# Memory tokens and the sliding mask fetched during the convolution, and gate chunks taken ahead of the sliding queries' low parts

## The chip, the cores and the metric

The kernel runs on the 8 NeuronCores of one Trainium2 chip, one program on all of them. The time is that of the slowest core, in device microseconds. Each core computes its own 128 rows of the output; there is no exchange between cores. The slower cores of a run thus set the time, and the profile that is read below is that of the slowest one, core 6.

## The reference

One layer of a hybrid streaming encoder, on 1024 tokens of width 1024. A combined projection `u @ w_in` feeds three mixers and three gates; their sum goes through an output projection, then a cross-attention to 256 memory tokens, then a SwiGLU block.

```python
u = _rms(x, norm_mix[i])
(dq, dckv, iq, ik, iw, sq, sk, sv, zz, xbc, dt, gates) = _split_cols(u @ w_in[i], IN_SPLITS)
y_dsa = dsa_mixer(...) @ w_br_dsa[i]      # top-k sparse attention
y_swa = swa_mixer(...) @ w_br_swa[i]      # sliding window of two chunks (128 frames)
y_ssm = mamba2_mixer(...) @ w_br_ssm[i]   # causal convolution, chunked scan
merged = g[:, :, 0] * y_dsa + g[:, :, 1] * y_swa + g[:, :, 2] * y_ssm
x = x + merged @ w_out[i]
x = x + memory_cross_attention(_rms(x, norm_xa[i]), _rms(mem, norm_mem[i]), ...)
x = x + swiglu_ffn(_rms(x, norm_ffn[i]), ffn_w_gate_up[i], ffn_w_down[i])
```

## The kernel before, in words

**Weights as a stream.** All weights come in one host-ordered stream of 512 KB chunks (`wstream`), which SyncE's queue fetches into a ring of `N_RAW = 7` buffers `wraw`. Each fp32 chunk is split in two: ScalarE rounds it to `wH` (`round_chunks`, L1186), VectorE takes the low part `wL = wraw - wH` (`rest_chunks`, L1615). TensorE then does three products for each (`gemm`, L647: hi x hi, hi x low, low x hi). `wH` and `wL` are rings of `N_SPLIT = 5`. SyncE issues chunk c when the low part of chunk c-7 is done, ScalarE rounds chunk c when TensorE has used chunk c-5.

**Numbers of chunks.** A tile of 512 columns is 4 chunks. In the stretch of interest the stream is: `xbc` 18 to 29 (the convolution, one chunk each, some 12 us apart), `z` 30 to 37, `sq0` (sliding queries) 38 to 41, `sq1` 42 to 45, `gate2` 46 to 49, `gate3` 50 to 53, `gate0` 54 to 57, `gate1` 58 to 61.

**Order of the work.** Each engine runs a list that is written out by hand, in order, and waits on semaphores. Between the products of `sq1` and the sliding attention, VectorE has to produce in its written order: low parts of chunks; `dqs` (`other_half`, L1701); the sum of the sliding queries' squares (L1814); `sqs`, the sliding queries' low parts (L1701); `skl`, the keys' low parts (L1818); `memory_gain(0)` and `memory_gain(1)` (L1835), which take the transposed memory tokens out of the PSUM banks 4, 5 and 6, 7; then for each pair of heads `b_max(u)` (L1851, L1856). How far low parts run ahead is told by `rest_past(name, less)`: up to the end of the named tile, less so many, plus 4. TensorE does `b_scores(u)`, one chunk of `gate0` or `gate1`, the values of pair u-2 and the transposes of pair u-1 (`b_turn`, which waits for ScalarE's exponentials, L1407). It may write the score bank 4 only after `memory_gain(0)` and goes on at u = 2 only after `memory_gain(1)`.

**Transfers beside the stream.** `xv` holds the two 512 KB tiles of memory tokens, `bar` a 512 KB broadcast row that bars keys outside the sequence. GpSimd makes `swm`, the mask of the sliding window, out of the last 256 columns of `bar` (`sliding_mask`, L594 to L600). All three go through SyncE's queue, between chunks 43 and 45 of the stream. The whole of `bar` is read for the first time at L1870, behind the sliding attention.

Of the kernel before, what the change touches and what calls it, by code (L numbers as in the profile page):

```python
# [168 lines left out]
def build(nc, ap, out):  # L169
# [8 lines left out]
    with ctx:  # L178
# [3 lines left out]
        def sb(name, shape, dt=F32, stack=ctx):  # L182
            return stack.enter_context(nc.sbuf_tensor(name, shape, dt))
# [4 lines left out]
        pcol, rowp, live = sb("pcol", [P, P]), sb("rowp", [P, 4 * HEADS]), sb("live", [P, NB])  # L188
        small = sb("small", [P, 320])
        mL = sb("mL", [P, MT, KT, P], F32R)  # L190
        counted, steps = sb("counted", [P, S]), sb("steps", [P, 30], I32)
        wraw = sb("wraw", [P, N_RAW, WORDS])
# [46 lines left out]
        gates = sb("gates", [P, 3 * D], F32, g1)  # L239
        s_tok, swm = sb("s_tok", [P, D], F32, g1), sb("swm", [P, 2 * P], F32, g1)  # L240
        bar, scr = sb("bar", [P, S], F32, g1), sb("scr", [P, 512], F32, g1)
# [188 lines left out]
        def _(sp):  # L430
# [48 lines left out]
            for c in range(n_ctx + NB - 3, n_chunks):  # L479
                if c_ffn <= c < c_ffn + EARLY:  # L480
                    continue
                if c == n_ctx + NB:

                    sp.wait_ge(x_tr, NB)
                    sp.dma_start(sc[:, :], ap["bar"][0].partition_broadcast(P)).then_inc(s_bar, 16)
                if c == tiles["sq1"][0] + 1:

                    done(sp, f"xbc{XBC_ORDER[-1]}")
                    sp.dma_start(xv[:, 0, :], ap["mem"][0, 0:P, :]).then_inc(m_in, 16)
                if c == tiles["sq1"][0] + 2:  # L490
                    sp.dma_start(xv[:, 1, :], ap["mem"][0, P:2 * P, :]).then_inc(m_in, 16)
                if c == tiles["sq1"][0] + 3:
                    sp.dma_start(bar[:, :], ap["bar"][0].partition_broadcast(P)).then_inc(s_bar2, 16)
                if c == tiles["mem1"][0]:

                    sp.wait_ge(d_fin, 3)
                    sp.dma_start(xres[:, :], ap["x_win"][OWN]).then_inc(s_x, 16)
                chunk(c)
                if c_early <= c < c_early + EARLY:
                    chunk(c_ffn + c - c_early)  # L500
# [8 lines left out]
        def _(pool):  # L509
# [72 lines left out]
            def sliding_mask():  # L582
# [7 lines left out]
                for half in range(2):  # L590
                    pool.tensor_tensor(by_head[:, :, :, half * HD:(half + 1) * HD], skr,
                                       wide(by(sm_(N_SK, 4), 2), [P, 2, 2, HD]), ALU.mult).then_inc(qk_sc, 1)
                pool.wait_ge(s_bar2, 16)
                pool.memset(bar[0:CHUNK, S - CHUNK:S], BARRED).then_inc(masked, 1)  # L594
                pool.wait_ge(masked, 1)
                pool.tensor_copy(swm[:, :], bar[:, S - 2 * P:S]).then_inc(swm_s, 1)
                pool.wait_ge(swm_s, 1)
# [6 lines left out]
                pool.tensor_scalar(sm_(N_SQ, HEADS), sm_(N_SQ, HEADS), AT_SCALE, None, ALU.mult).then_inc(qk_sc, 1)  # L604
                pool.tensor_scalar(sm_(N_Q, HEADS), sm_(N_Q, HEADS), AT_SCALE, None, ALU.mult).then_inc(qk_sc, 1)

            def memory_rest(m):
# [12 lines left out]
            def own_skip():  # L620
# [5 lines left out]
            besides = {tiles[f"xbc{XBC_ORDER[2]}"][0]: own_norms, tiles[f"xbc{XBC_ORDER[4]}"][0]: own_scaled, tiles[f"xbc{XBC_ORDER[4]}"][0] + 1: threshold,  # L626
                       tiles["z0"][0]: sliding_mask, tiles["swa0"][0]: own_x, tiles["dsa0"][0]: own_skip, c_sparse + N_SPLIT + 2: lambda: memory_rest(0), c_sparse + N_SPLIT + 4: lambda: memory_rest(1)}
            for c in range(n_chunks):
# [9 lines left out]
        def _(pe):  # L638
# [239 lines left out]
            turn_row(banks(6), s_tok).then_inc(p_t, 1)  # L878
            pe.wait_ge(m_in, 16 * MT)
            pe.wait_ge(p_lo, 1)  # L880
            turn_row(banks(4), xv[:, 0, :]).then_inc(m_tr, 1)
            pe.wait_ge(qk_sc, 2)
# [3 lines left out]
            pe.wait_ge(p_lo, 5)  # L886
            turn_row(banks(6), xv[:, 1, :]).then_inc(m_tr, 1)

# [285 lines left out]
        def _(act):  # L1174
# [284 lines left out]
            for u in range(HEADS + 1):  # L1459
# [9 lines left out]
                if u in (2, 4):  # L1469

                    m = u // 2 - 1
                    act.wait_ge(b_s, PAIRS)
                    act.wait_ge(m_g, MT)
                    act.wait_ge(m_in, 16 * MT)
                    act.wait_ge(tk_val, 8)
                    act.activation(counted[:, :], xv[:, m, :], ACT.Square, accum_out=sm_(MSS + m)).then_inc(m_ss, 1)
                    act.activation(flat(mH[:, m, :, :]), mem_g[:, m, :], ACT.Copy).then_inc(m_hi, 1)
# [126 lines left out]
        def _(dve):  # L1604
# [223 lines left out]
            rest_past("sq1")  # L1828
            rest_past("gate2", 2)
            dve.wait_ge(p_hi, 3)  # L1830
# [6 lines left out]

            rest_past("gate2")
            key_rest(4, flat(skh[:, :, :]), flat(skl[:, :, :]), ps[:, 2, :], SK)
            memory_gain(0)  # L1840
            rest_past("gate3")
            memory_gain(1)

# [14 lines left out]
            dve.wait_ge(swm_s, 3)  # L1859
            dve.wait_ge(qk_sc, 5)  # L1860
            for u in range(PAIRS):
                b_max(u)
                rest_chunks(c_sliding + u + AHEAD)

# [323 lines left out]
```

## Time and profile before

| | |
|---|---|
| median of 3 runs | 638.39 us (637.16 to 639.01) |
| profiled execution, own time | 637.87 us |
| its span on the slowest core (core 6) | 636.0 us, so 1.87 us lie around it |
| TensorE, VectorE, ScalarE busy on that core | 94%, 72%, 65% |
| chain that ended last | TensorE 72%, VectorE 15%, DMA 5%, ScalarE 4% |

### The profile page before, as it was taken

Reading aid. Unit: us, or ns where it says so; the run is one execution under the profiler, and the core shown is the slowest. Engines: PE = TensorE matmul, PEld = TensorE weight load, DVE = VectorE, ACT = ScalarE, POOL = GpSimd, SP = SyncE. Lnnn points to the kernel's source line nnn. Section 1 sums busy time; section 2 is a strip of 40 time slices with the busy share of each in tenths; the row PEclk is TensorE's granted clock in tenths of the full one; section 3 lists DMA queues with packets and bytes.
Section 4 is the critical chain, followed back from the end, with each engine's and each line's share of the span. In section 5 each row is a group of like instructions: output and inputs, shape, how many; then the busy total and the mean of one; then the engine's idle time right before and its main releaser. Section 6 shows DMA issues by size and latency. Waiting matters only on the chain.

```text
span 636.0 us, 8420 instructions; the slowest of 8 cores (628.2 to 636.0 us)
## 1 busy us (share of the span) xinstructions
PE 600.1 (94%) x3167; PEld 507.3 (80%) x3167; DVE 457.7 (72%) x531; ACT 414.3 (65%) x589; POOL 65.3 (10%) x168
## 2 busy tenths in 40 slices
PE   7989999999999999769989999999999989999996
PEld 6989987888888888559788888787867777788885
DVE  3785788543545597797757664799798848899994
ACT  5775565877756257848666554668565536988882
POOL 3111351232211001000021001000000000000000
PEclk9989999999999999998979999999999999999999
DMA  8844663211011039975222330467999846999970
GB/s 237 286 133 111 199 198 92 75 60 40 33 34 44 27 107 267 323 239 167 92 94 100 100 131 3 145 215 250 316 280 338 298 178 220 322 340 319 326 289 33
DMA packets 31704, 112.29 MB, mean 177 GB/s; under 512 B 3760, under 2 KB 4144, under 8 KB 31664
## 3 DMA queue, kind: packets, MB, share of 16 engines
q1 hardware_dynamic: 31664, 111.76, 54.8%
q8 instruction: 25, 0.41, 0.3%
q14 instruction: 15, 0.12, 0.1%
HBM read 111.22 MB, written 0.52 MB: 176 GB/s over the span
## 4 chain that ended last, share of the span: by engine, by line
PE 72%; DVE 15%; DMA 5%; ACT 4%; issue 3%; SPq 0%; DVEq 0%; ACTq 0%
PE ps L647 22%; DVE wL L1615 7%; PE ps L672 6%; PE ps L826 6%; PE ps L827 6%; PE ps L828 6%; PE ps L987 4%; DMA wraw<-in_wstream 3%; PE ps L692 2%; PE ps L694 2%; PE ps L693 2%; PE ps L1157 2%; PE ps L1159 2%; PE ps L1158 2%; PE ps L850 1%
## 5 line engine op out<-in xcount | busy, mean ns | idle before, releaser
L1615 DVE TENSOR_TENSOR wL<-wraw,wH 128x1024 fp32r<-128x1024 f32 x145 | 177.5, 1255 | 16.2 <-ACT wH L1186 13.7
L1186 ACT ACTIVATE wH<-wraw 128x1024 fp32r<-128x1024 f32 x151 | 155.6, 1053 | 30.3 <-PE ps L647 13.4
L1781 DVE SCALAR_TENSOR_TENSOR acc<-ps,pcol,acc 128x1023 f32<-128x1023 f32 (+5 forms) x36 | 41.3, 1148 | 59.4 <-ACT acc L1288 58.6
L826 PE MATMUL ps<-uH,wH 128*128 128x512 f32 x160 | 64.2, 401 | 0.6 <-DVE sc L1730 0.6
L828 PE MATMUL ps<-uH,wL 128*128 128x512 f32 x160 | 63.3, 395 | 0.0
L827 PE MATMUL ps<-uL,wH 128*128 128x512 f32 x160 | 63.2, 395 | 0.0
L647 PE MATMUL ps<-wH,a0H 128*128 128x512 f32 x128 | 53.0, 414 | 8.6 <-DVE wL L1615 8.0
L647 PE MATMUL ps<-wH,a1H 128*128 128x512 f32 (+1 forms) x144 | 56.7, 394 | 2.2 <-ACT xv L1545 0.8
L1615 DVE TENSOR_TENSOR wL<-wffn,wH 128x1024 fp32r<-128x1024 f32 x45 | 52.8, 1221 | 5.5 <-ACT wH L1186 4.1
L647 PE MATMUL ps<-wH,a1L 128*128 128x512 f32 (+1 forms) x144 | 55.3, 384 | 0.0
L647 PE MATMUL ps<-wL,a1H 128*128 128x512 f32 (+1 forms) x144 | 55.3, 384 | 0.0
L647 PE MATMUL ps<-wH,a0L 128*128 128x512 f32 x128 | 52.2, 408 | 0.0
L647 PE MATMUL ps<-wL,a0H 128*128 128x512 f32 x128 | 52.0, 406 | 0.0
L1186 ACT ACTIVATE wH<-wffn 128x1024 fp32r<-128x1024 f32 x45 | 46.5, 1058 | 8.1 <-PE ps L647 4.8
L987 PEld LDWEIGHTS ps<-kvt,pT 128*128 128x128 f32 x256 | 38.6, 197 | 10.3 <-ACT pT L1450 6.6
L1329 ACT ACTIVATE counted<-sc,small 128x1024 f32<-128x1024 f32 x31 | 38.3, 1235 | 5.8 <-POOL small L572 5.6
L987 PE MATMUL ps<-kvt,pT 128*128 128x64 f32 x256 | 36.9, 270 | 3.9 <-ACT pT L1450 2.5
L647 PEld LDWEIGHTS ps<-wH,a0H 128*128 128x128 f32 x128 | 24.4, 191 | 15.8 <-DVE wL L1615 8.3
L826 PEld LDWEIGHTS ps<-uH,wH 128*128 128x128 f32 x160 | 30.1, 188 | 7.9 <-DVE sc L1730 1.0
L828 PEld LDWEIGHTS ps<-uH,wL 128*128 128x128 f32 x160 | 30.1, 188 | 7.2
L827 PEld LDWEIGHTS ps<-uL,wH 128*128 128x128 f32 x160 | 30.1, 188 | 6.9
L1443 ACT ACTIVATE tmp<-tmp,small 128x1024 f32<-128x1024 f32 x16 | 19.9, 1241 | 23.0 <-DVE small L1915 23.0
(323 smaller groups left out, 1264.0 us busy)
## 6 DMA issues: line engine op xcount, KB each, us to landing
wraw<-in_wstream SPq DMA_DIRECT2D x151, 512.0 KB, 6.2
wffn<-in_wstream SPq DMA_DIRECT2D x45, 512.0 KB, 13.6
xin<-in_x_win SPq DMA_DIRECT2D x4, 512.0 KB, 8.8
wraw<-in_wstream SPq DMA_DIRECT2D x4, 344.0 KB, 9.6
kvt<-in_x_win SPq DMA_DIRECT2D x2, 512.0 KB, 8.7
sc<-in_x_win SPq DMA_DIRECT2D x2, 512.0 KB, 8.5
xv<-in_mem SPq DMA_DIRECT2D x2, 512.0 KB, 9.7
sc<-in_bar SPq DMA_DIRECT2D x1, 512.0 KB, 7.3
```

Of the source, the lines that this page charges most:

```text
L647: done = mm(*args, **kwargs)
L672: last = turn(dst[:, k * P:(k + 1) * P], src[:, k * P:(k + 1) * P], ident[:, :])
L692: mm(dst, uH[:, b, k, :], cH[:, k, :], start=(k == 0), stop=False)
L826: mm(dst, w, uH[:, b0:b1, k, :], start=(k == 0), stop=False)
L827: mm(dst, w, uL[:, b0:b1, k, :], start=False, stop=False)
L828: last = mm(dst, wl, uH[:, b0:b1, k, :], start=False, stop=(k == KT - 1))
L987: ins = mm(ps[:, bank_no(f"dv{half}"), o:o + HD], pT[:, u % 2, b * P:(b + 1) * P], kvt[:, b, HD:2 * HD], start=(b == 0), stop=(b == NB - 1))
L1186: act.activation(hi, src, ACT.Copy).then_inc(w_hi, 1)
L1329: act.activation(counted[:, :], sc[:, :], ACT.Sign, scale=sm_(TNEG), bias=sm_(TMAG), accum_out=sm_(TSUM))\
L1443: act.activation(tmp[:, u % 2, :], tmp[:, u % 2, :], ACT.Exp, bias=sm_(DNEG + u), scale=sm_(N_Q + u), accum_out=sm_(DSUM + u))\
L1615: dve.tensor_tensor(lo, src, hi.bitcast(F32), ALU.subtract).then_inc(w_lo_d, 1)
L1781: dve.scalar_tensor_tensor(out=acc[:, t % 2, a + back:S], in0=conv_out(t)[:, 0:S - a - back], scalar=col(CW + tap * XC + j), in1=acc[:, t ...
```

## The change

Memory tokens get a tile of their own, `mtok`, in space that `mL` takes later, and `swm` gets one outside of the shared region. SyncE fetches both memory tiles and the 256 columns of the mask (a broadcast of 128 KB straight into `swm`) ahead of chunk 23 of the stream, and `bar` ahead of chunk 58. GpSimd no longer copies the mask, and bars `bar`'s last columns later. VectorE takes the low parts of all four `gate3` chunks ahead of `sqs`, and those of `gate0` chunks 56 and 57 and `memory_gain(1)` behind `b_max(0)`.

```diff
@@ allocation
+        mtok = sb("mtok", [P, MT, D], F32, g)
         mL = sb("mL", [P, MT, KT, P], F32R)
+        swm = sb("swm", [P, 2 * P])
@@ SyncE
                 if c == tiles["sq1"][0] + 1:
                     done(sp, f"xbc{XBC_ORDER[-1]}")
-                    sp.dma_start(xv[:, 0, :], ap["mem"][0, 0:P, :]).then_inc(m_in, 16)
-                if c == tiles["sq1"][0] + 2:
-                    sp.dma_start(xv[:, 1, :], ap["mem"][0, P:2 * P, :]).then_inc(m_in, 16)
-                if c == tiles["sq1"][0] + 3:
+                if c == tiles[f"xbc{XBC_ORDER[5]}"][0]:
+                    for m in range(MT):
+                        sp.dma_start(mtok[:, m, :], ap["mem"][0, m * P:(m + 1) * P, :]).then_inc(m_in, 16)
+                    sp.dma_start(swm[:, :], ap["bar"][0, S - 2 * P:S].partition_broadcast(P)).then_inc(m_in, 16)
+                if c == tiles["gate1"][0]:
                     sp.dma_start(bar[:, :], ap["bar"][0].partition_broadcast(P)).then_inc(s_bar2, 16)
@@ GpSimd, sliding_mask and the new sparse_mask (at gate0)
-                pool.wait_ge(s_bar2, 16)
-                pool.memset(bar[0:CHUNK, S - CHUNK:S], BARRED).then_inc(masked, 1)
-                pool.wait_ge(masked, 1)
-                pool.tensor_copy(swm[:, :], bar[:, S - 2 * P:S]).then_inc(swm_s, 1)
+                pool.wait_ge(m_in, 16 * (MT + 1))
+                pool.memset(swm[0:CHUNK, 2 * P - CHUNK:2 * P], BARRED).then_inc(swm_s, 1)
...
+            def sparse_mask():
+                pool.wait_ge(s_bar2, 16)
+                pool.memset(bar[0:CHUNK, S - CHUNK:S], BARRED).then_inc(masked, 1)
@@ VectorE
-            rest_past("gate2", 2)
+            rest_past("gate2")
             dve.wait_ge(p_hi, 3)
             other_half(banks(6), PAIRS, sqs, SQ, p_lo)
...
-            rest_past("gate2")
             key_rest(4, flat(skh[:, :, :]), flat(skl[:, :, :]), ps[:, 2, :], SK)
             memory_gain(0)
-            rest_past("gate3")
-            memory_gain(1)
...
+            rest_past("gate3", 2)
             for u in range(PAIRS):
                 b_max(u)
+                if u == 0:
+                    rest_past("gate3")
+                    memory_gain(1)
                 rest_chunks(c_sliding + u + AHEAD)
```

On VectorE, between the sum of squares and the second pair's `b_max`, the program of before reads as follows (`xkT` is what `memory_gain` writes, the ISA rows are `b_max`):

```order
131 L1814 TENSOR_REDUCE small<-tmp 128x16
132 L1615 TENSOR_TENSOR wL<-wraw,wH 128x1024 x3
133 L1701 SCALAR_TENSOR_TENSOR sqs<-ps,pcol,sqs 64x8x128 x2
134 L1615 TENSOR_TENSOR wL<-wraw,wH 128x1024 x2
135 L1818 SCALAR_TENSOR_TENSOR skl<-ps,pcol,skh 128x512
136 L1835 TENSOR_TENSOR xkT<-ps,pcol 128x1024
137 L1615 TENSOR_TENSOR wL<-wraw,wH 128x1024 x4
138 L1835 TENSOR_TENSOR xkT<-ps,pcol 128x1024
139 L1851 ISA tmp,small<-ps,swm 128x256
```

With the change the same place reads:

```order
131 L1822 TENSOR_REDUCE small<-tmp 128x16
132 L1623 TENSOR_TENSOR wL<-wraw,wH 128x1024 x5
133 L1709 SCALAR_TENSOR_TENSOR sqs<-ps,pcol,sqs 64x8x128 x2
134 L1826 SCALAR_TENSOR_TENSOR skl<-ps,pcol,skh 128x512
135 L1843 TENSOR_TENSOR xkT<-ps,pcol 128x1024
136 L1623 TENSOR_TENSOR wL<-wraw,wH 128x1024 x2
137 L1855 ISA tmp,small<-ps,swm 128x256
138 L1855 ISA small 128x1
139 L1855 ISA tmp,small<-ps,swm 128x256
140 L1855 ISA small 128x1
141 L1860 SCALAR_TENSOR_TENSOR small<-small,rowp 128x1 x2
142 L1623 TENSOR_TENSOR wL<-wraw,wH 128x1024 x2
```

Two low parts moved from behind `sqs` to in front of it, and two low parts and the second `memory_gain` (the row after the last one shown) moved behind the first `b_max`.

On SyncE's queue the program of before has, from the broadcast for the index scores on:

```order
21 L485 DMA sc<-in_bar 128x1024
22 L455 DMA wraw<-in_wstream 128x1024 x31
23 L489 DMA xv<-in_mem 128x1024
24 L455 DMA wraw<-in_wstream 128x1024
25 L491 DMA xv<-in_mem 128x1024
26 L455 DMA wraw<-in_wstream 128x1024
27 L493 DMA bar<-in_bar 128x1024
28 L455 DMA wraw<-in_wstream 128x1024 x53
```

With the change:

```order
21 L489 DMA sc<-in_bar 128x1024
22 L459 DMA wraw<-in_wstream 128x1024 x11
23 L495 DMA mtok<-in_mem 128x1024 x2
24 L496 DMA swm<-in_bar 128x256
25 L459 DMA wraw<-in_wstream 128x1024 x35
26 L498 DMA bar<-in_bar 128x1024
27 L459 DMA wraw<-in_wstream 128x1024 x40
```

The memory tokens moved 20 chunks ahead, `bar` moved 13 chunks back, and one transfer of 128 KB was added.

## Rows read from the trace of the kernel before

**Rows 1.** Spans and mean granted clocks: slowest core and medians of dies.

```profile
core 6: 636.0 us, clock 0.986
...
die 0 (median of its cores): 630.9 us, clock 0.990
die 1 (median of its cores): 631.9 us, clock 0.993
```

**Rows 2.** TensorE in order of time, its waits: start, us, instruction [idle before <-releaser].

```profile
256.35 0.50 PE L647 MATMUL ps<-wH,a0H 128*128 128x512 f32 x1 [1.56 <-DVE wL L1615]
260.32 0.47 PE L647 MATMUL ps<-wH,a0H 128*128 128x512 f32 x1 [2.32 <-DVE wL L1615]
265.23 0.50 PE L647 MATMUL ps<-wH,a0H 128*128 128x512 f32 x1 [0.55 <-DVE wL L1615]
...
274.50 0.51 PE L647 MATMUL ps<-wH,a0H 128*128 128x512 f32 x1 [2.68 <-DVE wL L1615]
...
285.35 0.66 PE L672 MATMUL ps<-ident,tmp 128*128 128x128 f32 x4 [3.11 <-ACT tmp L1407]
```

**Rows 3.** Chain that ended last, 238 to 292 us: start, us, what.

```profile
240.22 13.73 DMA wraw<-in_wstream
...
260.20 6.58 DMA wraw<-in_wstream
...
286.48 2.22 PE ps L647 x6
```

**Rows 4.** ScalarE in order of time, 249 to 285 us.

```profile
253.97 1.06 ACT L1186 ACTIVATE wH<-wraw 128x1024 fp32r<-128x1024 f32 x1 [3.38 <-DMA wraw<-in_wstream]
...
266.80 1.06 ACT L1186 ACTIVATE wH<-wraw 128x1024 fp32r<-128x1024 f32 x1 [0.22 <-DMA wraw<-in_wstream]
...
284.02 0.60 ACT L1407 ACTIVATE tmp<-tmp,small 128x256 f32<-128x256 f32 x1 [5.81 <-DVE small L1856]
```

**Rows 5.** VectorE in order of time, 250 to 284 us.

```profile
255.06 1.23 DVE L1615 TENSOR_TENSOR wL<-wraw,wH 128x1024 fp32r<-128x1024 f32 x1 [3.21 <-ACT wH L1186]
256.32 2.60 DVE L1701 SCALAR_TENSOR_TENSOR dqs<-ps,pcol,dqs 64x1024 fp32r<-64x1024 f32 x2
...
262.82 1.22 DVE L1814 TENSOR_REDUCE small<-tmp 128x16 f32<-128x1024 f32 x1 [0.38 <-ACT tmp L1391]
...
270.59 2.60 DVE L1701 SCALAR_TENSOR_TENSOR sqs<-ps,pcol,sqs 64x1024 fp32r<-64x1024 f32 x2 [3.14 <-ACT sqs L1368]
...
283.08 0.41 DVE L1851 CUSTOM_DVE_ANT_0 tmp<-ps,swm 128x256 f32<-128x256 f32 x1
```

**Rows 6.** SyncE's queue in order of time: start, us to issue, transfer.

```profile
237.50 0.65 SPq L493 DMA_DIRECT2D bar<-in_bar  x1
```

**Rows 7.** Stretches of core 6: us; PE, PEld, DVE, ACT, POOL busy; PEclk, DMA share, GB/s.

```profile
240.00:255.00 15.00, 14.79 (x75) 12.25 (x73) 11.00 (x10) 10.50 (x11) 3.05 (x6) 1.00 1.00 276
...
285.30:290.10 4.80, 4.75 (x22) 4.27 (x23) 3.40 (x8) 4.71 (x11) 0.00 (x0) 0.65 0.57 199
```

**Rows 8.** First use of the whole bar, VectorE in order of time.

```profile
306.79 1.23 DVE L1870 TENSOR_TENSOR sc<-sc,bar 128x1024 f32<-128x1024 f32 x1
```

**Rows 9.** Around the new place of the transfers: SyncE's issues, landings of 78:82, ScalarE's rounding.

```profile
78.88 1.81 SPq L455 DMA_DIRECT2D wraw<-in_wstream  x2
...
DMA to landing us min/median/max: 3.9/7.9/8.6
...
100.99 1.06 ACT L1186 ACTIVATE wH<-wraw 128x1024 fp32r<-128x1024 f32 x1
```

**Rows 10.** Waits of TensorE on core 3, 228 to 312 us: total, times, longest.

```profile
PE ps L647 <- DVE wL L1615: 4.7, 3, 2.2
PE ps L672 <- ACT tmp L1407: 3.1, 1, 3.1
```

**Rows 11.** First matmul of the sparse scores, core 5 then core 6: ns min/median/max, first and last start.

```profile
L966 PE MATMUL ps<-kh,dqs x32: 391/398/481, 310.2 to 381.2; 128*128 128x512 f32 x32
L966 PE MATMUL ps<-kh,dqs x32: 393/398/776, 310.3 to 385.2; 128*128 128x512 f32 x32
```

More of the change, by code:

```diff
@@ L189, in build @@
         small = sb("small", [P, 320])
+        g = ExitStack()
+        mtok = sb("mtok", [P, MT, D], F32, g)
+        g.close()
         mL = sb("mL", [P, MT, KT, P], F32R)
+        swm = sb("swm", [P, 2 * P])
         counted, steps = sb("counted", [P, S]), sb("steps", [P, 30], I32)
@@ L239, in build @@
         gates = sb("gates", [P, 3 * D], F32, g1)
-        s_tok, swm = sb("s_tok", [P, D], F32, g1), sb("swm", [P, 2 * P], F32, g1)
+        s_tok = sb("s_tok", [P, D], F32, g1)
         bar, scr = sb("bar", [P, S], F32, g1), sb("scr", [P, 512], F32, g1)
@@ L626, in _ @@
             besides = {tiles[f"xbc{XBC_ORDER[2]}"][0]: own_norms, tiles[f"xbc{XBC_ORDER[4]}"][0]: own_scaled, tiles[f"xbc{XBC_ORDER[4]}"][0] + 1: threshold,
-                       tiles["z0"][0]: sliding_mask, tiles["swa0"][0]: own_x, tiles["dsa0"][0]: own_skip, c_sparse + N_SPLIT + 2: lambda: memory_rest(0), c_sparse + N_SPLIT + 4: lambda: memory_rest(1)}
+                       tiles["z0"][0]: sliding_mask, tiles["gate0"][0]: sparse_mask, tiles["swa0"][0]: own_x, tiles["dsa0"][0]: own_skip, c_sparse + N_SPLIT + 2: lambda: memory_rest(0), c_sparse + N_SPLIT + 4: lambda: memory_rest(1)}
             for c in range(n_chunks):
@@ L878, in _ @@
             turn_row(banks(6), s_tok).then_inc(p_t, 1)
-            pe.wait_ge(m_in, 16 * MT)
+            pe.wait_ge(m_in, 16 * (MT + 1))
             pe.wait_ge(p_lo, 1)
-            turn_row(banks(4), xv[:, 0, :]).then_inc(m_tr, 1)
+            turn_row(banks(4), mtok[:, 0, :]).then_inc(m_tr, 1)
             pe.wait_ge(qk_sc, 2)
@@ L886, in _ @@
             pe.wait_ge(p_lo, 5)
-            turn_row(banks(6), xv[:, 1, :]).then_inc(m_tr, 1)
+            turn_row(banks(6), mtok[:, 1, :]).then_inc(m_tr, 1)
             def memory(i, dst, between):
@@ L1473, in _ @@
                     act.wait_ge(m_g, MT)
-                    act.wait_ge(m_in, 16 * MT)
+                    act.wait_ge(m_in, 16 * (MT + 1))
                     act.wait_ge(tk_val, 8)
-                    act.activation(counted[:, :], xv[:, m, :], ACT.Square, accum_out=sm_(MSS + m)).then_inc(m_ss, 1)
+                    act.activation(counted[:, :], mtok[:, m, :], ACT.Square, accum_out=sm_(MSS + m)).then_inc(m_ss, 1)
                     act.activation(flat(mH[:, m, :, :]), mem_g[:, m, :], ACT.Copy).then_inc(m_hi, 1)
```

## The prediction

> **What bounds the kernel now.** I read the spans of the cores first: the slowest, core 6, takes 636.0 us, while the medians of the two dies are 630.9 and 631.9 [rows 1]. So any gain has to reach the slowest core, and the typical core is some 4.6 us quicker. Then TensorE in order of time. Between 250 and 290 us it stands idle five times, 1.56, 2.32, 0.55, 2.68 and 3.11 us, 10.2 us in sum [rows 2]. Four of these waits end with a low part of VectorE, the fifth with ScalarE's exponentials of the first pair of heads. Then I asked what VectorE waited for. The chain that ended last runs in this stretch through a transfer of 13.73 us for chunk 45, and through another of 6.58 us for chunk 53 [rows 3]. Chunk 45 reaches ScalarE after 3.38 us of idling [rows 4], and VectorE has idled 3.21 us when its low part begins at 255.06 [rows 5]. Behind `dqs` VectorE idles twice more: 0.38 us, and 3.14 us until ScalarE has the sliding queries' high parts [rows 5]. Everything else between 256.32 (`dqs`) and 283.08 (`b_max(0)`) is VectorE at work: 26.76 - 3.52 = 23.24 us. In this stretch VectorE is the bound and TensorE only shows it.
>
> **Transfers out of the way.** The two tiles of memory tokens and `bar` are issued right ahead of chunk 45, the last of them at 237.50 [rows 6]. Chunk 45 leaves at 240.22 and takes 13.7 us to land [rows 3], while the queue moves 276 GB/s with all engines full [rows 7]. The three are 1.57 MB, so 5.7 us at this rate. Chunk 45 would land at some 248.3 instead of 253.95. ScalarE was free for it 3.38 us before it came, at 250.6, so 2.3 us of the 5.7 are margin and the gain is capped by ScalarE: VectorE's low part starts 3.2 us earlier, at 251.85, and `dqs` at 253.1. The Trainium skill (DMA: Bandwidth & Descriptors, section Bandwidth) gives each core of a pair that streams together about 358 GB/s; by that the three would cost an estimated 4.4 us, chunk 45 would land at 249.6, and the cap would still be ScalarE's. The later chunks follow in the same queue: chunk 53 was rounded at 266.80, with only 0.22 us of waiting [rows 4]; its issue hangs on the low part of chunk 46 (260.20, [rows 3]), which comes 3.2 us earlier, and it lands some 4 us earlier at least.
>
> **The new places cost nothing that I can find.** At chunk 23 the queue issues at 78.88 and again behind it (two chunks in 1.81 us), landings there take at most 8.6 us, and ScalarE rounds chunk 23 only at 100.99 [rows 9]. It lands by 88.9, so there are 12 us of margin. The two tiles are 1.05 MB, 3.8 us at 276 GB/s; the 128 KB mask is bounded from below by nothing and from above by a full 512 KB tile, 1.9 us. Sum 3.8 to 5.7 us, hidden under the margin; if that cover were gone, each us of lateness would delay the index scores by as much. SyncE itself spends three issues of at most 0.65 us [rows 6] with nothing urgent queued. GpSimd loses one copy, off every path: `b_max`, the first reader of the mask, waited for other things. The added wait of GpSimd for `bar` has only small scalings of the norms ahead of it and the low parts of the memory tokens behind it, far later. `bar` leaves ahead of chunk 58, near 264 us, takes at most as long as chunk 45 did, and is needed at 306.79 [rows 8], which the gain moves to about 297. It holds up chunks 58 on by 1.9 to 2.8 us at a time when each has more than 5 us until it is rounded. Value taken: zero.
>
> **VectorE's order.** Moving two low parts ahead of `sqs` adds no work. Their 2.4 us go into the 3.14 us of idling, and since the chain begins 3.2 us earlier while ScalarE's `sqs` also comes earlier with the products of `gate2`, I expect both idles (3.5 us) to be gone or down to tenths. So TensorE finds chunks 52 and 53 ready and the wait of 2.68 us goes. Then `b_max(0)` stands ahead of two low parts and `memory_gain(1)`. Its work until the exponentials start is 283.08 to 284.02, 0.94 us. The end of `memory_gain(1)` comes at 256.32 - 3.21 + 23.24 + 0.94 = 277.3. The first `b_max` comes 1.2 + 2.4 + 0.94 = 4.6 us ahead of that, at 272.7; from there to the first transposes of a pair it takes 285.35 - 283.08 = 2.27 us, and to the next product 286.48 - 283.08 = 3.4 us [rows 2, 3, 5], so TensorE is through with its scores of pair 2 at 276.1. There it meets a **new wait**, for `memory_gain(1)`, until 277.3, 1.2 us. Before, this product (chunk 56) began at 286.48. TensorE is thus 9.1 us ahead, and everything behind it, the sliding pairs, each bounded by TensorE, moves along.
>
> **The clock.** From 285.3 to 290.1 the granted clock was 0.65, after the waits of 2.68 and 3.11 us [rows 7, 2]: 4.8 x 0.35 = 1.7 us lost. With one wait of 1.2 us in its place it may stay at 1.00. So core 6 gains between 9.1 and 10.8; I take 10.
>
> **Other cores.** Core 3 waited 4.7 + 3.1 = 7.8 us in this stretch [rows 10], against 10.2 on core 6. Of core 6's waits some 1.1 us stay (10.2 - 9.1); the same 1.1, and no slow clock, leave core 3 6.7. Midway is 8.3 us for a typical core.
>
> **Sum.** On the profiled execution: 637.87 - 10 = 627.9 if core 6 stays the slowest as it was. But part of its lateness is luck: from the first to the last sparse score it took 74.9 us and core 5 71.0 [rows 11], and such a fall of the clock can hit another core. With the spread of 4.6 us kept and the typical gain: 631.4 - 8.3 + 4.6 + 1.87 = 629.6. Midway 628.8. The median of the runs shown is 0.5 above the profiled execution, so 629.3 us, 9.1 less than before (1.4%).
>
> **Rivals.**
> 1. *ScalarE holds `sqs` back.* The 3.14 us of idling shrink by nothing but move, because ScalarE rounds two more chunks ahead of `sqs` as before and its own chain is as long. For: chunk 53, the gate's copy and the root stand ahead of it in order. Against: that chain started late because of chunk 53's landing. Then `memory_gain(1)` ends at 277.3 + 3.1 = 280.4, core 6 gains 6.0 to 7.7, the time is about 632.
> 2. *The queue stays as slow.* If the 13.7 us are contention of eight cores for memory rather than 1.57 MB in front, chunk 45 still lands near 254, and only the order pays: 9.1 - 3.2 = 5.9 us, time 632.5. Against: the queue moved 276 GB/s, and all cores drop the same 1.57 MB.
> 3. *The clock falls elsewhere.* TensorE meets 20 transposes in a row behind `gate2` and the new wait of 1.2 us; one more fall costs 1.7 us (the row of 0.65), on core 6's bad stretch 3.9 (rows 11): 631 to 633. The Trainium skill (TensorE: Matmul & The Clock Gate, Part 4: PE-mode transpose) says that transposes do not count as TensorE activity in the way products do. By that rule the fall would stay and the time would be an estimated 631.0; the row of 0.65 covers a stretch behind waits and transposes both, so it does not decide.
> 4. *Slower: VectorE blocks on a chunk ahead of `sqs`.* VectorE now must have the low parts of chunks 52 and 53 before `sqs`. Rounded at 266.80 as before [rows 4], chunk 53 is through ScalarE at 267.9 and VectorE, with chunk 52's low part first, through it by some 269.9, 0.7 us ahead of 270.59 [rows 5]. Each us beyond that goes to `sqs` and the sliding attention one to one. It becomes slower than before when the chunk comes more than 0.7 + 9.1 us later than it did; its transfer would have to take 16.4 us instead of 6.58 [rows 3]. At 20 us it gives 637.9 + 3.6 = 641.5. Only a queue far fuller than any here does that.
> 5. *No change*: the gain is swallowed at a later place that is tied to the clock on the wall. Behind this stretch nothing arrives but `bar`, the residual and weights, each asked for by what was used; I see no such place.
>
> **How the numbers follow.** A difference of 0.3% (1.9 us) is about what a measurement of this kernel can tell from none. Chances: forecast 0.62; rival 1 0.12; rival 2 0.07; rival 3 0.11; rival 4 0.04; rival 5 0.04. The forecast's own bounds are 627.9 - 0.8 (core 6 gaining 10.8) and 631. Rivals 1 to 3 reach 633. The range 626.5 to 633.5 leaves out the last two and a little on each side. Faster: 0.62 + 0.12 + 0.07 + 0.11 = 0.92, less 0.01 for a mix of rivals 1, 2 and 3, so 0.91; same 0.05; slower 0.04.
>
> **What would show it.** Right: chunk 45 lands within 9 us and no wait for a transfer of some 3 us stands ahead of `dqs`; VectorE works without a gap of over 0.5 us from `dqs` to `memory_gain(1)`; TensorE has no wait ahead of chunk 52, one of about 1 us ahead of chunk 56, and about 1 us ahead of chunk 46 behind `dqs`; product 56 begins near 277; from there on the stages are as long as before. Wrong: a wait ahead of `sqs` of 2 us or more (rival 1), landings of over 12 us at chunks 45 to 48 (rival 2), a granted clock under 0.8 in 270 to 290 us (rival 3), or VectorE idle for `wH` ahead of `sqs` (rival 4).

## The result and the profile after

| | before | after |
|---|---|---|
| median on the same chip | 637.77 us (637.02 to 639.01) | 627.96 us (626.51 to 628.52) |
| ratio, 95% interval | | 0.9846 [0.9827, 0.9866] |
| span of the slowest core, profiled execution | 636.0 us, core 6 | 626.6 us, core 1 |
| mean of the eight spans' ends | 631.4 us | 624.2 us |

The change gains 9.8 us, 1.5%. Forecast were 9.1 us and a time of 629.3, so the result is 1.3 us under the forecast and inside its range. Executions in which one die ran at a lower clock than the other are left out of all comparisons. The spans, to be held against [rows 1]:

```profile
core 1: 626.6 us, clock 0.988
...
die 0 (median of its cores): 625.3 us, clock 0.990
die 1 (median of its cores): 622.6 us, clock 0.993
```

The slowest core is now another one, so a row of core 1 after, held against a row of core 6 before, compares different cores; where that matters the mean of the eight is given too. Where a core is named below it is the slowest of its run, or one that is typical for the point.

TensorE on core 1, in order of time, its waits between 250 and 300 us (start, us, instruction [idle before <-releaser]). It answers to [rows 2]:

```profile
257.05 0.47 PE L655 MATMUL ps<-wH,a0H 128*128 128x512 f32 x1 [0.88 <-DVE wL L1623]
...
277.70 0.50 PE L655 MATMUL ps<-wH,a0H 128*128 128x512 f32 x1 [1.03 <-DVE xkT L1843]
...
280.31 1.10 PE L937 MATMUL ps<-skv,pT 128*128 128x64 f32 x8 [0.94 <-ACT pT L1421]
...
298.25 1.10 PE L937 MATMUL ps<-skv,pT 128*128 128x64 f32 x8 [0.69 <-ACT pT L1421]
```

Of the five waits of before (10.2 us) four are gone and the one ahead of chunk 46 is down from 2.32 us to 0.88, as forecast. The new wait ahead of product 56 (1.03 us) stands where it was forecast, and the product begins at 277.70 (forecast 277.3). The third row is one that was not forecast, 0.94 us ahead of the values of the first pair of heads. The last row, 0.69 us, is not new: the kernel before has it too, at 307.15 on core 6.

VectorE on core 1, which answers to [rows 5]:

```profile
250.65 2.36 DVE L1623 TENSOR_TENSOR wL<-wraw,wH 128x1024 fp32r<-128x1024 f32 x2 [0.81 <-ACT wH L1194]
253.05 2.60 DVE L1709 SCALAR_TENSOR_TENSOR dqs<-ps,pcol,dqs 64x1024 fp32r<-64x1024 f32 x2
...
260.22 5.76 DVE L1623 TENSOR_TENSOR wL<-wraw,wH 128x1024 fp32r<-128x1024 f32 x5
266.51 2.60 DVE L1709 SCALAR_TENSOR_TENSOR sqs<-ps,pcol,sqs 64x1024 fp32r<-64x1024 f32 x2 [0.53 <-ACT sqs L1376]
...
273.21 0.42 DVE L1855 CUSTOM_DVE_ANT_0 tmp<-ps,swm 128x256 f32<-128x256 f32 x1
...
274.16 2.35 DVE L1623 TENSOR_TENSOR wL<-wraw,wH 128x1024 fp32r<-128x1024 f32 x2
276.43 1.22 DVE L1843 TENSOR_TENSOR xkT<-ps,pcol 128x1024 f32<-128x1024 f32 x1
277.56 0.42 DVE L1855 CUSTOM_DVE_ANT_0 tmp<-ps,swm 128x256 f32<-128x256 f32 x1
```

`dqs` begins at 253.05 (forecast 253.1, before 256.32). That it agrees so closely is partly luck, as core 6, for which the forecast was made, has it at 252.47; the mean of the eight moved by 3.0 us, where 3.2 were forecast. From there to the end of the second `memory_gain` VectorE idles once, 0.53 us ahead of `sqs`, where it had idled 3.14; on the other seven cores that wait is gone. The first `b_max` stands at 273.21, ahead of two low parts and `memory_gain(1)`.

ScalarE on core 1, beside [rows 4]:

```profile
262.72 1.07 ACT L1194 ACTIVATE wH<-wraw 128x1024 fp32r<-128x1024 f32 x1 [1.43 <-DMA wraw<-in_wstream]
...
274.15 0.60 ACT L1415 ACTIVATE tmp<-tmp,small 128x256 f32<-128x256 f32 x1 [2.70 <-DVE small L1860]
...
278.50 0.60 ACT L1415 ACTIVATE tmp<-tmp,small 128x256 f32<-128x256 f32 x1 [2.12 <-DVE small L1860]
...
279.68 0.57 ACT L1421 ACTIVATE pT<-ps 128x512 f32<-128x512 f32 x1
```

The first row is where core 1's 0.53 us come from: chunk 53 reached ScalarE at 262.72, 4.1 us earlier than before, and ScalarE was there 1.43 us ahead of it. The last two explain the unforecast wait. ScalarE does the exponentials of pair 1 (278.50) and only then the copy of pair 0 (279.68) that TensorE's values need, and the exponentials wait for the second `b_max`, which VectorE now does behind two low parts and `memory_gain(1)`.

The chain that ended last, 236 to 300 us, beside [rows 3]:

```profile
256.94 5.76 DMA wraw<-in_wstream
262.72 1.07 ACT wH L1194
...
276.51 1.14 DVE xkT L1843
...
279.78 0.49 ACT pT L1421
...
280.31 1.10 PE ps L937 x8
```

Of the two transfers on this chain only chunk 53's is left. SyncE's issues of chunk 45 and of the whole bar, beside [rows 6]:

```profile
240.25 0.33 SPq L459 DMA_DIRECT2D wraw<-in_wstream  x1
...
262.98 0.42 SPq L498 DMA_DIRECT2D bar<-in_bar  x1
```

And the landing of that chunk 45:

```profile
DMA to landing us min/median/max: 5.6/5.6/5.6
```

So 5.6 us in place of 13.7. Over all cores it is 5.2 to 6.5 us (mean 5.7) in place of 11.3 to 14.7 (mean 13.1). Two stretches tell the clock. Columns as in [rows 7]:

```profile
263.00:285.00 22.00, 19.89 (x123) 17.05 (x122) 20.43 (x39) 17.11 (x32) 1.94 (x4) 1.00 0.98 293
300.00:330.00 30.00, 27.91 (x158) 24.43 (x159) 19.55 (x31) 18.52 (x29) 5.28 (x2) 0.89 0.22 76
```

The fall to 0.65 behind `gate2` is gone. Core 1 has one in the sparse scores instead, a mean of 0.89 over 30 us. The first matmul of the sparse scores on core 5 and then on core 4, beside [rows 11], shows the price:

```profile
L974 PE MATMUL ps<-kh,dqs x32: 391/397/481, 299.6 to 370.7; 128*128 128x512 f32 x32
L974 PE MATMUL ps<-kh,dqs x32: 393/398/775, 300.6 to 375.2; 128*128 128x512 f32 x32
```

71.1 us at a clock of 1.00, 74.6 where it fell: 3.5 us. From the first sparse score to the end of the core the two differ by 2.8 us (322.6 and 325.4): core 5's clock falls once behind the scores, to 0.86 between 396 and 408 us, where core 4's stays at 1.00.

The places in time, mean of the eight cores, and what was won up to each:

| | before | after | won |
|---|---|---|---|
| `dqs` begins | 254.97 | 251.96 | 3.0 |
| `sqs` begins | 269.14 | 265.04 | 4.1 |
| product 56 begins | 284.97 | 276.23 | 8.7 |
| first sparse score | 307.91 | 300.21 | 7.7 |
| end | 631.43 | 624.15 | 7.3 |

8.7 us arrive at product 56. The sliding pairs give 1.0 back, the sparse scores 0.4 (five cores with a fallen clock where it had been three). The other 2.1 us of the slowest core's 9.4 are spread: before, core 6 stood 4.6 us above the mean, and now core 1 stands 2.5 above it. Over all comparable executions with their cores on record, 15 of the kernel before and 7 of the kernel after, the mean of the eight spans went from 631.7 to 623.9 us, and the slowest core's distance from it from 4.05 to 2.1: 7.8 and 2.0 us, together the 9.8 gained. So the smaller spread is no accident of the one profiled execution.

### The profile page after: what moved, and what is told of

Its sections match the earlier page's. It is cut to its first block, busy times and chain, and to the rows that moved or that the text cites. A ratio compares the mean times of both kernels' runs of the same rounds, so it can differ in the third digit from the quotient of the medians.

```text
span 626.6 us, 8422 instructions; the slowest of 8 cores (620.8 to 626.6 us)
## 1 busy us (share of the span) xinstructions
PE 597.9 (95%) x3167; PEld 505.7 (81%) x3167; DVE 456.1 (73%) x531; ACT 414.1 (66%) x589; POOL 67.0 (11%) x168
## 4 chain that ended last, share of the span: by engine, by line
PE 75%; DVE 15%; ACT 4%; issue 3%; DMA 2%; SPq 0%; DVEq 0%; ACTq 0%
PE ps L655 23%; PE ps L680 6%; DVE wL L1623 6%; PE ps L834 6%; PE ps L835 6%; PE ps L836 6%; PE ps L995 4%; PE ps L858 2%; PE ps L700 2%; PE ps L702 2%; PE ps L701 2%; PE ps L1165 2%; PE ps L1166 2%; PE ps L1167 2%; DMA xin<-in_x_win 1%
## 5 line engine op out<-in xcount | busy, mean ns | idle before, releaser
L1194 ACT ACTIVATE wH<-wraw 128x1024 fp32r<-128x1024 f32 x151 | 155.1, 1053 | 24.2 <-PE ps L655 11.3
L655 PEld LDWEIGHTS ps<-wH,a1H 128*128 128x128 f32 x144 | 27.1, 188 | 8.8 <-issue 2.7
```

The costliest lines, as they stand in the source:

```text
L655: done = mm(*args, **kwargs)
L1194: act.activation(hi, src, ACT.Copy).then_inc(w_hi, 1)
```

## Experiments

Below, "dqs to 56" is the time from `dqs` to product 56 (29.6 to 30.8 us before; after, 24.2 on seven cores and 24.7 on core 1) and "56 to scores" that from product 56 to the first sparse score (22.8 before where the clock held, 23.8 after). A ratio is always to runs of the kernel before on the same chip, which took 636.4 to 639.4 us. A stage without a core named is that of most cores of the profiled execution.

**The two parts apart.** `e2_transfers` is the kernel after with VectorE's order of before:

```diff
-            rest_past("gate2")
+            rest_past("gate2", 2)
...
+            rest_past("gate2")
             key_rest(4, flat(skh[:, :, :]), flat(skl[:, :, :]), ps[:, 2, :], SK)
             memory_gain(0)
+            rest_past("gate3")
+            memory_gain(1)
...
-            rest_past("gate3", 2)
             for u in range(PAIRS):
                 b_max(u)
-                if u == 0:
-                    rest_past("gate3")
-                    memory_gain(1)
                 rest_chunks(c_sliding + u + AHEAD)
```

`e3_order` is the kernel before with the same edit the other way round.

> Only the transfers are moved (memory tokens, mask, bar); VectorE keeps the order of before. If VectorE's chain is the bound (theory), dqs starts near 253 as in the changed kernel, sqs near 266.5, then the old order follows: 12.5 us to the first b_max, 3.4 us to product 56, which begins near 282.4 instead of 277.7; the waits of TensorE ahead of chunk 52 and ahead of the first transposes of a pair are there again (2 to 3 us each). The kernel is 4.7 us slower than the changed one, or 6.4 if the clock falls again behind the two waits: 632.7 to 634.4 us. If the transfers were all of it (rival), it is as fast as the changed kernel, 628. If the moved transfers give nothing (rival: the queue is slow anyway), it is at 637.8.

> Only VectorE's order is changed; memory tokens and bar are fetched between chunks 43 and 45 as before. Theory: chunk 45 still lands near 254, dqs starts near 256.3, VectorE takes the low parts of chunks 52 and 53 in its idle time and sqs starts near 270.6 as before; b_max(0) near 277.5, memory_gain(1) ends near 282, product 56 near 282.1: 4.4 us gained, plus up to 1.7 of clock: 631.7 to 633.4 us. Both parts then add up to the whole within 1 us. Rival (VectorE blocks ahead of sqs, since chunk 53 comes late): sqs starts after 271.5 and less than 3.5 us is gained.

Transfers alone: ratio 0.9950 [0.9933, 0.9966], 3.2 us. Order alone: 0.9908 [0.9885, 0.9930], 5.9 us, on two executions (630.91 and 632.49 us). The sum is 9.1, beside 9.8 for both. The times with the transfers alone (633.8 to 634.8 us) lie where the expectation puts them if the clock falls behind the two waits, and it did on five of the eight cores. With the transfers alone TensorE (core 5) still waits twice behind `sqs`:

```profile
269.82 0.50 PE L655 MATMUL ps<-wH,a0H 128*128 128x512 f32 x1 [1.89 <-DVE wL L1623]
...
280.67 1.12 PE L680 MATMUL ps<-ident,tmp 128*128 128x128 f32 x4 [3.08 <-ACT tmp L1415]
```

and VectorE idles ahead of `sqs`, because it has nothing put there to do:

```profile
265.92 2.60 DVE L1709 SCALAR_TENSOR_TENSOR sqs<-ps,pcol,sqs 64x1024 fp32r<-64x1024 f32 x2 [2.36 <-ACT sqs L1376]
```

With the order alone (core 4) the wait ahead of chunk 46 is as long as in [rows 2]:

```profile
259.86 0.47 PE L647 MATMUL ps<-wH,a0H 128*128 128x512 f32 x1 [2.32 <-DVE wL L1615]
...
281.28 0.50 PE L647 MATMUL ps<-wH,a0H 128*128 128x512 f32 x1 [0.93 <-DVE xkT L1835]
```

and chunk 45, issued behind the three transfers, lands late; the view of its issue ends with

```profile
DMA to landing us min/median/max: 12.6/12.6/12.6
```

Behind a late `dqs` (253.8 in the mean) the order still does its own part: dqs to 56 is 25.5 us in the mean, 4.5 less than before, and with the transfers moved too it takes another 4.6 off (28.9 to 24.3). The two edits share almost nothing.

**Where the margin of chunk 45 ends.** The forecast said that ScalarE caps the gain of the transfers, so that a few us of lateness are free. `e4_bar_back` puts one of the three transfers back ahead of chunk 45, `e11_memory_back` the other two:

```diff
# e4_bar_back
-                if c == tiles["gate1"][0]:
+                if c == tiles["sq1"][0] + 3:
                     sp.dma_start(bar[:, :], ap["bar"][0].partition_broadcast(P)).then_inc(s_bar2, 16)
# e11_memory_back
+                if c in (tiles["sq1"][0] + 1, tiles["sq1"][0] + 2):
+                    m = c - tiles["sq1"][0] - 1
+                    sp.dma_start(mtok[:, m, :], ap["mem"][0, m * P:(m + 1) * P, :]).then_inc(m_in, 16)
                 if c == tiles[f"xbc{XBC_ORDER[5]}"][0]:
-                    for m in range(MT):
-                        sp.dma_start(mtok[:, m, :], ap["mem"][0, m * P:(m + 1) * P, :]).then_inc(m_in, 16)
```

> The changed kernel with bar alone back at its old place, ahead of chunk 45 (the mask still comes by its own transfer). Theory of the cap: chunk 45 lands some 2 to 3 us later than in the changed kernel (near 248.5) but still ahead of 250.6, when ScalarE is free, so dqs starts at 253 as before; what is left is chunk 53 landing up to 1.5 us later, which delays sqs. Time 628.0 to 629.5 us. If every us in the queue counts (rival), it is slower by 2 to 2.8 us: 630 to 631.

> The changed kernel with the two memory tiles alone (1.05 MB) back between chunks 43 and 45; bar and mask stay at their new places. Theory of the cap: chunk 45 lands near 249 to 249.6, still ahead of ScalarE being free at 250.6, so dqs starts at its place and nothing is lost on most cores: 628.0 to 628.8 us, even though all three transfers at the old place cost 3 to 4 us. Rival (each us in the queue counts, or the memory tokens' lateness holds the transposes): 630 us or more.

| 512 KB tiles right ahead of chunk 45 | chunk 45 lands after | `dqs` | ratio |
|---|---|---|---|
| none (after) | 5.2 to 6.5 us, mean 5.7 | 251.96 | 0.9846 [0.9827, 0.9866] |
| one (`e4_bar_back`) | 7.0 to 9.2 us, mean 8.2 | 252.15 | 0.9840 [0.9823, 0.9856] |
| two (`e11_memory_back`) | 8.2 to 11.2 us, mean 9.4 | 251.93 | 0.9856 [0.9828, 0.9885] |
| three (`e3_order`) | 11.0 to 13.3 us, mean 12.1 | 253.81 | 0.9908 [0.9885, 0.9930] |

With one tile back VectorE on core 1 has the very same wait, and it is ScalarE's:

```profile
250.17 2.36 DVE L1623 TENSOR_TENSOR wL<-wraw,wH 128x1024 fp32r<-128x1024 f32 x2 [0.81 <-ACT wH L1194]
252.57 2.60 DVE L1709 SCALAR_TENSOR_TENSOR dqs<-ps,pcol,dqs 64x1024 fp32r<-64x1024 f32 x2
```

One core pays all the same: on core 5 later chunks of the stream reach ScalarE late (waits of 0.62 and 0.87 us), and its product 56 comes 1.1 us later, 25.3 us behind `dqs`. With two tiles back core 3, where chunk 45 took 11.2 us, begins to pay at `dqs`. Its ScalarE:

```profile
251.69 1.06 ACT L1195 ACTIVATE wH<-wraw 128x1024 fp32r<-128x1024 f32 x1 [0.90 <-DMA wraw<-in_wstream]
```

So the first two of the three tiles move neither the mean `dqs` nor the time, and the third moves `dqs` by 1.9 us (3.0 in the kernel before): a cap, not a price per MB. The rival of `e4_bar_back`, a gain in proportion to the bytes, fell.

**The two parts of the order apart.** `e8_lows_only` keeps the low parts ahead of `sqs` and takes the first `b_max` back behind `memory_gain(1)`; `e9_max_only` does it the other way round:

```diff
# e8_lows_only
             memory_gain(0)
+            rest_past("gate3")
+            memory_gain(1)
...
-            rest_past("gate3", 2)
...
-                if u == 0:
-                    rest_past("gate3")
-                    memory_gain(1)
# e9_max_only
-            rest_past("gate2")
+            rest_past("gate2", 2)
...
+            rest_past("gate2")
             key_rest(4, flat(skh[:, :, :]), flat(skl[:, :, :]), ps[:, 2, :], SK)
```

> The changed kernel without b_max(0) ahead: low parts of chunks 52 and 53 stay ahead of sqs, then skl, the first memory_gain, the low parts of chunks 54 to 57, the second memory_gain and then b_max(0). Theory: b_max(0) starts near 277.1 instead of 273.2, product 56 near 280.4 instead of 277.7, so 2.7 us slower than the changed kernel: 630.7 us, with TensorE waiting near 2 to 3 us for the exponentials of the first pair. Rival (the place of b_max(0) is worth nothing, as VectorE does the same work): 628.

> The changed kernel with the low parts of chunks 52 and 53 back behind sqs, b_max(0) still ahead of the low parts of 56 and 57 and of the second memory_gain. Theory: sqs starts where it did in the changed kernel (13.0 us behind dqs, ScalarE and the written order allow no earlier), then two more low parts stand in the chain: product 56 comes 2.4 us later, near 26.6 us behind dqs instead of 24.2, and the wait ahead of chunk 52 is back: 630.4 us. Rival: TensorE needed 52 and 53 later than that, nothing lost: 628.

`e8_lows_only`: 0.9892 [0.9875, 0.9908], dqs to 56 26.4 us. TensorE on core 6:

```profile
278.30 0.94 PE L680 MATMUL ps<-ident,tmp 128*128 128x128 f32 x4 [3.08 <-ACT tmp L1415]
```

`e9_max_only`: 0.9894 [0.9864, 0.9923], dqs to 56 26.6 us. TensorE and VectorE on core 5:

```profile
269.88 0.50 PE L655 MATMUL ps<-wH,a0H 128*128 128x512 f32 x1 [1.87 <-DVE wL L1623]
```

```profile
265.96 2.60 DVE L1709 SCALAR_TENSOR_TENSOR sqs<-ps,pcol,sqs 64x1024 fp32r<-64x1024 f32 x2 [2.39 <-ACT sqs L1376]
```

Each half brings back the wait that it had removed and not the other's. In time each loses some 3 us of the whole change (0.9892 and 0.9894 against 0.9846), where the stage is 2.2 to 2.4 us longer on most cores. In `e8_lows_only` the two new waits of 1 us, ahead of product 56 and of the values, are gone as well, but the clock falls behind the wait of 3 us, on all eight cores. The slowest, core 6:

```profile
278.00:285.00 7.00, 6.70 (x35) 6.03 (x36) 4.21 (x14) 6.24 (x15) 0.00 (x0) 0.76 0.76 235
```

That uses up what the absent wait at the values gives, and 56 to scores is 24.1 us in the mean, beside 24.0 in the kernel after. The order within VectorE's list thus also decides on the clock. The granted clock of all profiles says so, by the longest wait of TensorE on each core in each of two stretches (us; the counts are cores of eight):

| | wait, 253 to 266 us | cores whose clock fell | wait, 266 to 290 us | cores whose clock fell |
|---|---|---|---|---|
| before | 1.7 to 2.3 | 3 | 1.9 to 3.1 | 4 |
| `e2_transfers` | 0.9 | 0 | 1.9 to 3.1 | 5 |
| `e3_order` | 1.5 to 2.3 | 5 | 0.9 to 1.0 | 0 |
| `e8_lows_only` | 0.9 | 0 | 3.0 to 3.1 | 8 |
| `e9_max_only` | 0.9 | 0 | 1.9 | 3 |
| after (two profiles) and `e4`, `e5`, `e6`, `e7`, `e10`, `e11` | 0.9; 1.2 and 1.7 on one core each | 0 | 1.0 at most | 0 |

**The waits that are left.** `e5_gain_first` puts `memory_gain(1)` behind one low part fewer, `e6_copy_first` lets ScalarE copy pair 0 ahead of the exponentials of pair 1, and `e7_both` does both:

```diff
# e5_gain_first, VectorE
                 if u == 0:
-                    rest_past("gate3")
+                    rest_chunks(c_sliding + 3)
                     memory_gain(1)
-                rest_chunks(c_sliding + u + AHEAD)
+                else:
+                    rest_chunks(c_sliding + u + AHEAD)
# e6_copy_first, ScalarE
             for u in range(PAIRS + 1):
+                if u == 1:
+                    b_copy(0)
                 if u < PAIRS:
                     b_exp(u)
-                if u >= 1:
+                if u >= 2:
                     b_copy(u - 1)
```

> The changed kernel with the second memory_gain behind the low part of chunk 56 and ahead of b_max(1), the low part of 57 behind b_max(1). Theory (the wait ahead of product 56 ends with this memory_gain): product 56 begins 23.0 us behind dqs instead of 24.2, b_max(1) and its exponentials come as much earlier, but the values of pair 0 still wait for ScalarE's copy behind these exponentials (1.0 to 1.3 us): 1.1 us faster than the changed kernel. Rival (chunk 57 now late): TensorE waits for wL ahead of chunk 57 by about 1 us and nothing is gained.

> The changed kernel with ScalarE's copy of pair 0's transposes ahead of the exponentials of pair 1. Theory (the wait of 0.95 us ahead of the values of pair 0, new with the change, comes from ScalarE's order: the copy stands behind exponentials that wait for b_max(1)): this wait goes, the stretch from product 56 to the first sparse score is 22.8 us as before the change instead of 23.8; 0.95 us faster. Rival (the copy is late in itself): the wait stays.

> Both edits, the second memory_gain earlier and the copy first. Theory: they remove different waits in a row and add up, 2.0 us faster than the changed kernel, 626 us; product 56 23.0 us behind dqs, and 22.8 us from there to the first sparse score. Rival: TensorE then waits for pair 1's exponentials ahead of its transposes, and only 1 us remains.

| | dqs to 56 | 56 to scores | mean of the eight spans | times |
|---|---|---|---|---|
| after | 24.2 | 23.8 | 623.9 | 626.5 to 628.5, ratio 0.9846 [0.9827, 0.9866] |
| `e5_gain_first` | 23.1 | 23.8 | 622.8 | 627.0 to 627.6, ratio 0.9836 [0.9787, 0.9885] |
| `e6_copy_first` | 24.2 | 22.7 | 623.0 | 627.3 to 628.2, ratio 0.9843 [0.9814, 0.9873] |
| `e7_both` | 23.1 | 23.8 | 623.1 | 626.3 to 628.6, ratio 0.9838 [0.9796, 0.9880] |

The times, those of the slowest core, don't tell these from the kernel after. The stages do, and so does the mean of the eight spans over all comparable executions (7 of the kernel after, 3 or 4 of each variant). In `e5_gain_first` (core 7) the wait ahead of product 56 is gone, and the first wait behind `dqs` and chunk 46 is

```profile
278.21 1.10 PE L937 MATMUL ps<-skv,pT 128*128 128x64 f32 x8 [0.95 <-ACT pT L1421]
```

In `e6_copy_first` (core 2) it is the other way round: this one stands, and none ahead of the values of pair 0:

```profile
277.14 0.50 PE L655 MATMUL ps<-wH,a0H 128*128 128x512 f32 x1 [0.96 <-DVE xkT L1845]
```

That shows ScalarE's order as the cause of the 1.0 us that the sliding pairs gave back. Both together don't add up: TensorE on core 4 of `e7_both` waits at the values of the next pair,

```profile
281.56 1.10 PE L937 MATMUL ps<-skv,pT 128*128 128x64 f32 x8 [1.02 <-ACT pT L1421]
```

and ScalarE there shows the same pattern one pair on, the exponentials of pair 2 ahead of the copy of pair 1:

```profile
279.75 0.60 ACT L1415 ACTIVATE tmp<-tmp,small 128x256 f32<-128x256 f32 x1 [0.98 <-DVE small L1862]
...
280.94 0.57 ACT L1421 ACTIVATE pT<-ps 128x512 f32<-128x512 f32 x1
```

The rival of its expectation held in what it makes of the time, as the wait was handed on and 1 us remains, but not in the place: it had named the transposes of pair 1, and the wait stands at its values.

**A version ahead of both.** `e10_copies_first` is `e5_gain_first` with the copies of pairs 0 and 1 ahead of the next exponentials; `e1_after` is the kernel after unaltered, on the same chip.

```diff
             for u in range(PAIRS + 1):
+                if u in (1, 2):
+                    b_copy(u - 1)
                 if u < PAIRS:
                     b_exp(u)
-                if u >= 1:
+                if u >= 3:
                     b_copy(u - 1)
```

> Both earlier edits, and ScalarE's copy ahead of the next exponentials for pairs 0 and 1 (e7 had it for pair 0 alone and the wait of 1.0 us went on to the values of pair 1). Theory: the wait is VectorE's lead over ScalarE's order handed from pair to pair; with the second copy first too it ends there: from product 56 to the first sparse score 22.8 us, product 56 23.1 us behind dqs, so 2.0 us faster than the changed kernel, 625.8 to 626.2 us. Rival: it goes on to the values of pair 2, and the stretch stays at 23.8 us.

> The changed kernel itself, unaltered, beside the two others on this chip: 628 us, 24.2 us from dqs to product 56 and 23.8 us from there to the first sparse score on every core whose clock did not fall.

dqs to 56 is 23.1 us and 56 to scores 22.8: both waits are gone, and TensorE on core 5 has these between `dqs` and the sparse scores, and one more of 0.69 us, at 297.02:

```profile
256.05 0.47 PE L655 MATMUL ps<-wH,a0H 128*128 128x512 f32 x1 [0.87 <-DVE wL L1625]
...
294.78 1.10 PE L937 MATMUL ps<-skv,pT 128*128 128x64 f32 x8 [0.69 <-ACT pT L1421]
```

Two executions took 625.25 and 625.82 us, those of `e1_after` 627.86, 628.22 and 628.59 (ratio to before 0.9852 [0.9823, 0.9880]), and two of the kernel before 637.68 and 637.69. That is some 2.7 us less than the kernel after, where the stages account for 2.1; the mean of the eight spans is 621.6 us, 2.3 less. Two executions, beside two of the kernel before, give no interval, so it was repeated:

> The kernel of e10_copies_first once more, for an interval, since few of its runs were undisturbed. Theory: 2.0 us faster than the changed kernel, so 11.5 to 12.5 us faster than before: a ratio to before of 0.981 to 0.982, with product 56 23.1 us behind dqs and 22.8 us from there to the first sparse score. Rival (the waits that went are given back further on): the ratio of the changed kernel, 0.9846.

The repetition gave no execution that can be compared in time, so on the size it is inconclusive. Its stages on cores 2, 3, 6 and 7 are 23.1 us (23.8 on one) and 22.7 to 23.1 us. So the two removed waits are confirmed, and the size of the gain in time rests on two executions.

## Why the prediction was right, and where it was not

- **What bounds the stretch.** Right. TensorE's waits were VectorE's chain seen from outside. Shortening that chain took 8.7 us out of the stretch (mean of the cores).
- **Transfers.** Right in mechanism and in worth: `dqs` 3.0 us earlier in the mean against 3.2, and 3.2 us of time by `e2_transfers`. A size was off: chunk 45 landed at 245.80 on core 1 rather than at 248.3, 4.7 us ahead of its rounding and not 2.3. The three tiles cost the queue 6.4 to 7.3 us in the mean of the cores (12.1 us in `e3_order` and 13.1 in the kernel before, down to 5.7), not 5.7. The Trainium skill (DMA: Bandwidth & Descriptors, section Bandwidth) gives a rate by which they would cost an estimated 4.4 us; the trace does not agree, its 6.4 to 7.3 us for 1.57 MB are 215 to 245 GB/s. Neither figure mattered for the time, since ScalarE caps the gain.
- **New places at no cost.** Right. Chunk 23 landed at 92.24 on core 1, over 8 us ahead of its rounding; `bar`, issued at 262.98, landed at 271.94. Behind it ScalarE waits for a chunk on one core alone (0.32 us for chunk 58 on core 7), and TensorE on none. `e4_bar_back` shows that `bar`'s own move neither cost nor gained.
- **VectorE's order.** Right. 3.52 us of idling behind `dqs` fell to 0.1 us on seven cores and 0.53 us on core 1; in the second profile of the same kernel, `e1_after`, three cores have 0.57 to 0.69 us, just over the 0.5 that the forecast had named. `memory_gain(1)` ended at 277.65 against 277.3, and the new wait ahead of product 56 was 1.03 us against 1.2.
- **"Everything behind it, the sliding pairs, each bounded by TensorE, moves along."** This step failed, by 1.0 us. It traced VectorE's new order to TensorE directly and not through ScalarE: the copy of pair 0 stands behind exponentials whose maxima VectorE now takes behind `memory_gain(1)`. `e6_copy_first` removes it with one edit on ScalarE.
- **The clock.** The fall in the named stretch is gone, as forecast, and with the reason given: in every kernel in which TensorE idled 1.9 to 3.1 us at once there the clock fell behind it on three to eight cores, and in none with waits of 1.0 us (the table under `e9_max_only`). The fall had taken 1.2 us from core 6 (56 to scores 24.0 us, beside 22.8 at full clock), not 1.7. Rival 3, that it falls elsewhere, held in part: in the sparse scores it fell on five cores instead of three, 1.1 to 3.7 us for a core. But the second profile of the same kernel has four, so that the change raised the number is not shown. The Trainium skill (TensorE: Matmul & The Clock Gate, Part 4: PE-mode transpose) says that transposes don't count as TensorE's activity in the way products do; by that the fall behind `gate2` would have stayed, for an estimated 631.0 us. It did not stay: the granted clock is 1.00 from 263 to 285 us, where 40 transposes stand, and in `e8_lows_only`, which has the same transposes and a wait of 3 us, it falls again. So the wait decides here; whether transposes count for less, no run here shows.
- **The typical core and the sum.** A typical core gained 7.3 us in the profiled execution (7.8 over all comparable ones) and not 8.3; the difference is the two steps above. The 8.3 also rested on 1.1 us of waits left (10.2 - 9.1), which does not fit the forecast's own list of two, of about 1 and of 1.2 us; 1.9 us of these two stayed on core 1. Core 6 itself gained 13.0 us, from 636.0 to 623.0, where the sum had taken 10: in the sparse scores alone its clock, which had fallen before, gave back 3.8 (74.9 us down to 71.1). The profiled execution took 628.52 us against a sum of 628.8, and that closeness is partly luck: the typical core came out 1.0 us worse than taken, and the spread between the cores, which shrank by 2.1 us, 1.4 us better. Most of the 1.3 us by which the median lies under the forecast comes from its last term: the median was put 0.5 us above the profiled execution and came out 0.56 below it.
- **Rivals 1, 2, 4 and 5** fell: VectorE idles 0.7 us at most ahead of `sqs`, chunk 45 lands in 6.5 us at most, VectorE waits for no chunk ahead of `sqs`, and the time moved.

Open is why the clock falls in the sparse scores. It fell there on three cores before, five after (four in `e1_after`), and eight in `e8_lows_only` and in `e9_max_only`; start times of that stage don't sort the cores that fell from those that did not. No run here was made to tell what sets it off.

## What to carry to other kernels

When TensorE waits, follow the releaser one engine further before costing anything: here five waits of TensorE were one late chain on VectorE, and the two edits to that chain added up. Count the clock with the waits: the long waits of this chain were also where the granted clock fell. Here a transfer in front of an urgent one cost nothing in time until it outlasted the slack of the engine that takes the data, and then its excess counted, so find that engine's free time first. When work is moved ahead on one in-order engine, read the order of the next engine too: what is late next is often a small copy that stands in line behind something that the move has made late, and removing it can hand the wait on by one step.

## What the runs showed of the hardware that was not expected

With all eight cores streaming, chunk 45 of 512 KB took 5.2 to 6.5 us to land, and 11.0 to 14.7 with three more tiles in front. In the mean of the cores one tile in front added 2.5 us, two 3.7, and three 6.4 to 7.3. The granted clock of cores that do the same work at nearly the same time differs: in the profiled execution of the kernel after it is 1.00 on core 5 and 0.89 on core 4 in the same 30 us of the sparse scores, which makes 3.5 us in that stage and 2.8 at the end, more than either of the waits that the experiments removed. In a kernel like this the slowest of eight cores is partly a draw.
